# First phase of a hybrid decoder block rebuilt: fifth x buffer, halved weight casts, three PSUM banks, moved v tiles

### Which function is being tuned?

```python
hn = rms_norm(h, norm1_g[l])
proj = hn @ w_in[l]
q, k, v = ...          # 12 heads of 64
u, z = ...             # 4 groups of 64
attn = mixture_of_dilations(q, k, v, slopes)     # windows (128,1), (512,4), (2048,16)
gmlp = chunked_spatial_gating(u, z, sgu_ln_g[l], sgu_ln_b[l], sgu_w[l], sgu_b[l])
mixed = jnp.concatenate([rms_norm(attn, attn_out_g[l]), rms_norm(gmlp, gmlp_out_g[l])], axis=-1)
h = h + mixed @ w_out[l]
hn = rms_norm(h, norm2_g[l])
h = h + jnp.square(jax.nn.relu(hn @ w_ff1[l])) @ w_ff2[l]
return rms_norm(h, final_norm_g)
```

### Which lines change?

- `xt` gets a fifth buffer, placed behind the others; tile `n+5` may be loaded when tile `n` is through. The first x tile is issued ahead of the gain `g1bc`, and `hm` and `gcol` are loaded after step 4.
- h tiles use banks 1, 2 and 3 (`h % 3`), and an h tile waits for the one three before it. The mix now uses bank 0 alone, in two halves: `mix(j, 0)` and `mix(j, 1)` behind the h tiles of quarters 0 and 1 of step `j+3`, each with its own half of `mix_gain`. Before it was one piece in quarter 3 of step `j+2`.
- v of own rows starts in step 2: `OWN_V` gives the own groups 0, 1, 3, 4, 6, 7, 9, 10 to steps 2, 4, 5, 7, 8, 10, 11, 13. In a kv step the v tiles come first. The phase has 14 steps, not 15.
- ScalarE takes `evac_x(n)` ahead of `norm_x(n+3)`; gelu and `z_square` come behind the h tiles of quarter 0, and `z_rs` in quarter 2. VectorE takes `evac_gate` ahead of `evac_uz`, `z_stats` in quarter 1 and `z_scale` in quarter 3.
- GpSimd takes in each step the cast, then `gate_shift` and `gate` of group `J-3`, then `z_center` of group `J-2`. The loads of `wv` come ahead of those of `wk`.
- The casts of `w_ff1` are halves (`cast("w1", i, half)`, 128 rows of 4 KB written). Eight halves, thus w1s 0 to 3, stand in steps 4 to 11; the eight halves of w1s 4 to 7 stand in attention passes 0 to 3, and the 16 casts of `w_ff2` in passes 4 to 11. Each pass has two casts, at the same two points as before.
- The last transposed gate result goes between the first four and the last three fills ahead of attention.

```diff
+    xt.append(place("xt4", [128, 1024], F32))
+    OWN_V = dict(zip([J for J in range(2, 14) if J - 1 in GG_IX or J == 13], GG))
     def h_tiles(J):
         if 0 <= J - 1 < 12 and (J - 1) not in GG_IX:
-            t = [("k", J - 1, m) for m in range(6)] + v(J - 1)
-            return [t[0:4], t[4:7], t[7:11], t[11:14]]
-        if J - 4 in GG_IX:
-            return [v(J - 4)[2 * i:2 * i + 2] for i in range(4)]
+            t = v(J - 1) + [("k", J - 1, m) for m in range(6)]
+            return [t[0:4], t[4:8], t[8:11], t[11:14]]
+        if J in OWN_V:
+            return [v(OWN_V[J])[2 * i:2 * i + 2] for i in range(4)]
...
-        bank = 2 + h % 2
+        bank = 1 + h % 3
...
-    CASTS = [[2 * P, 2 * P + 1] for P in range(5)] + [[5 + P] for P in range(5, 11)] + [[]]
+    CASTS = [("w1", 4 + i // 2, i % 2) for i in range(8)] + [("w2", i, 0) for i in range(16)]
...
-            if a >= 4:
-                sp.wait_ge(ss_done, a - 3)
-                sp.wait_ge(xs_done, a - 3)
-            sp.dma_start(out=xt[a % 4][:], in_=src[row0:row0 + 128, :]).then_inc(xt_in[a % 4], 16)
+            if a >= 5:
+                sp.wait_ge(ss_done, a - 4)
+                sp.wait_ge(xs_done, a - 4)
+            sp.dma_start(out=xt[a % 5][:], in_=src[row0:row0 + 128, :]).then_inc(xt_in[a % 5], 16)
...
+        def cast(what, i, half):
+            if what == "w1":
+                if half == 1:
+                    gp.wait_ge(w1s_out[i], 16)
+                gp.dma_start(out=w1s[i, :, 4 * half:4 * half + 4, :], in_=w_ff1[i, :, 4 * half:4 * half + 4, :]).then_inc(w1s_out[i], 16)
...
-        for J in range(2, 13):
-            j = gated(J)
+        for J in range(2, 14):
             if 4 <= J < 12:
                 gp.wait_ge(ss_done, 4 * J)
-                gp.dma_start(out=w1s[J - 4], in_=w_ff1[J - 4]).then_inc(w1s_out[J - 4], 16)
-            if j is not None:
-                z_center(j)
-                gate_shift(j)
-                gate(j)
+                cast("w1", (J - 4) // 2, J % 2)
+            if mixed(J) is not None:
+                gate_shift(mixed(J))
+                gate(mixed(J))
+            if gated(J) is not None:
+                z_center(gated(J))
...
-            for i in CASTS[P]:
-                gp.wait_ge(bias_done, P * 24 + 14 + 5 * (i - CASTS[P][0]))
+            for i in range(2):
+                gp.wait_ge(bias_done, P * 24 + 14 + 5 * i)
+                cast(*CASTS[2 * P + i])
...
-            if h >= 2:
-                h_left(pe, h - 2)
+            if h >= 3:
+                h_left(pe, h - 3)
...
+            if U == 0:
+                pe.wait_ge(lngm_done, 16)
+                for i in range(3):
+                    h_left(pe, len(HT) - 3 + i)
...
-        for k in PRE:
+        for k in PRE[:4]:
+            fill(k)
+        transpose_g(GG[7])
+        for k in PRE[4:]:
             fill(k)
```

145 lines of the change are left out of this document (76 added, 69 removed).

### What does the profiler show before the change?

One profiled execution on the slowest core, in us unless ns is written; L12 is line 12 of the kernel. 1 busy time (PEld: TensorE's weight loads), 2 busy tenths in 40 slices (PEclk: granted clock), 3 DMA queues, 4 the chain that ended last, 5 costly groups with the idle time before them and its releaser, 6 DMA issues.

```text
span 1933.9 us, 33630 instructions; the slowest of 8 cores (1917.7 to 1933.9 us)
## 1 busy us (share of the span) xinstructions
PE 1746.4 (90%) x11460; PEld 911.7 (47%) x11460; DVE 869.2 (45%) x1226; ACT 876.6 (45%) x1517; POOL 424.9 (22%) x357
## 2 busy tenths in 40 slices
PE   3677876899999997887899999999999999999997
PEld 2344544556556654544444444444444444444443
DVE  3545554348999997988412303214123032140102
ACT  4544453258999998875412313313223032131221
POOL 1212111200000000110322423314234133142330
PEclk9798998999999999998999999999999999999999
DMA  9585856256766577642635464356552643555433
GB/s 214 131 144 141 137 155 123 64 126 150 171 154 144 121 177 176 155 123 65 219 120 183 155 229 152 121 186 228 168 183 108 228 159 134 187 208 180 135 128 114
DMA packets 184132, 299.46 MB, mean 155 GB/s; under 512 B 115360, under 2 KB 134176, under 8 KB 174112
## 3 DMA queue, kind: packets, MB, share of 16 engines
q1 hardware_dynamic: 178176, 265.29, 43.1%
q0 software_dynamic: 5792, 32.02, 11.5%
HBM read 288.40 MB, written 57.67 MB: 179 GB/s over the span
## 4 chain that ended last, share of the span: by engine, by line
PE 68%; ACT 12%; issue 8%; DMA 7%; DVE 4%; ACTq 0%; SPq 0%; DVEq 0%
PE ps L1054 23%; PE ps L968 22%; ACT P L1170 6%; PE ps L948 6%; PE ps L886 5%; PE ps L931 4%; DMA xt<-x_halo 3%; PE ps L1021 2%; DMA xt<-x_own 2%; PE ps L994 2%; ACT acc L1178 2%; PE ps L865 1%; PE ps L880 1%; PE ps L954 1%; ACT junkx L1097 1%
## 5 line engine op out<-in xcount | busy, mean ns | idle before, releaser
L968 PE MATMUL ps<-hn2T,W1b 128*128 128x512 bf16 x2048 | 456.6, 380 | 2.3 <-ACT rl L1218 2.3
L1054 PE MATMUL ps<-W2b,aT 128*128 128x512 bf16 x2048 | 443.3, 379 | 0.0
L760 POOL TENSOR_TENSOR aT<-rl 128x512 bf16<-128x512 f32 x256 | 273.8, 1081 | 529.4 <-ACT rl L1218 529.2
L1054 PEld LDWEIGHTS ps<-W2b,aT 128*128 128x128 bf16 x2048 | 200.4, 98 | 241.6
L968 PEld LDWEIGHTS ps<-hn2T,W1b 128*128 128x128 bf16 x2048 | 199.3, 98 | 240.9 <-issue 5.5
L1170 ACT ACTIVATE P<-ps 128x1024 bf16<-128x1024 f32 x288 | 283.5, 1023 | 32.0 <-PE ps L994 30.7
L1218 ACT ACTIVATE rl<-ps 128x512 f32<-128x512 f32 x256 | 151.3, 597 | 275.7 <-PE ps L968 232.8
L1461 DVE TENSOR_TENSOR h<-h,ps 128x512 f32<-128x512 f32 x64 | 44.0, 688 | 508.8 <-PE ps L1054 508.8
L1224 ACT ACTIVATE junkc<-h 128x512 bf16<-128x512 f32 x64 | 40.3, 630 | 402.8 <-DVE h L1461 396.1
L1420 DVE TENSOR_TENSOR P<-P,wt 128x1024 bf16<-128x1024 bf16 x288 | 205.1, 712 | 24.7 <-ACT P L1170 24.1
L1021 PE MATMUL ps<-P,vaug 128*128 128x128 bf16 (+1 forms) x1920 | 178.9, 233 | 18.7 <-DVE acc L1448 12.9
(11 more groups left out here) (95 smaller groups left out, 1447.2 us busy)
## 6 DMA issues: line engine op xcount, KB each, us to landing
W1b<-w1s SPq DMA_DIRECT2D x64, 1024.0 KB, 8.7
W2b<-w2s SPq DMA_DIRECT2D x128, 512.0 KB, 7.2
vaug<-vrs SPq DMA_DIRECT2D x36, 512.0 KB, 6.2
xt<-x_own SPq DMA_DIRECT2D x32, 512.0 KB, 8.6
h<-x_res SPq DMA_DIRECT2D x32, 512.0 KB, 7.4
out<-ot SPq DMA_DIRECT2D x32, 512.0 KB, 6.3
vrs<-vst SPq DMA_DIRECT2D x12, 768.0 KB, 5.9
xt<-x_halo SPq DMA_DIRECT2D x16, 512.0 KB, 8.5
```

What stands on the lines that cost most here:

```text
L760: gp.tensor_tensor(out=aT[:, f, :], in0=rl[n % 2][:], in1=rl[n % 2][:], op=ALU.mult).then_inc(aT_done, 1)
L968: m = pe.matmul(ps[:, bk, :], lhsT=W1b[w1_buf(n)][:, c, cc * 128:(cc + 1) * 128], rhs=hn2T[T % 2][:, c, :], start=c == 0, stop=c == 7)
L1054: m = pe.matmul(ps[:, blk, :], lhsT=aT[:, f, blk * 128:(blk + 1) * 128], rhs=W2b[n % NW2][:, cc, :], start=g == 0 and cc == 0, stop=g == 7 ...
```

### How long did it take before?

| | us |
|---|---|
| median of 3 runs | 1937.01 (1931.02 to 1944.0) |
| the profiled execution | 1934.94 |
| its span, on core 6, the slowest | 1933.9 |
| spans of the other cores | 1917.7 to 1930.7 |
| TensorE busy | 1746.4 (90%) |
| VectorE / ScalarE / GpSimd busy | 869.2 / 876.6 / 424.9 |
| first transpose of x to first qk matmul, core 6 | 13.0 to 408.3 |
| first to last qk matmul (attention) | 408.3 to 917.3 |

### Faster or slower?

Run time went down by 3.2%.

The changed kernel takes **1874.49 us** (median of 4 runs, 1872.28 to 1882.66), the kernel before 1938.18 beside it (4 runs); the ratio is 0.968, 95% interval 0.964 to 0.973. It is faster by 64 us. The forecast was 81 us and the time 1856, with a range up to 1886. In some executions, whatever the kernel, the four cores of one half of the chip show a lower granted clock and the time is 4 to 13% longer; such executions are left out of every median here.

A forecast was written before the change was run, and what follows sets the result against it. The first phase was held not by TensorE's work but by two stops a cycle, a late x tile and gelu; 68 + 15 + 0 - 2 = 81 us less gives 1856 us, own range 1840 to 1876, 8-in-10 range 1834 to 1886.

The forecast's parts named there:

- The first phase: Steps ahead of attention: a three-step cycle takes 68.4 us, three cycles 205 against 272.9, thus 68 us less.
- Gelu's stop: Kv steps, quarter 1: TensorE stands 2.4 us while ScalarE is away for gelu, z_square and a norm; own steps not at all.
- 2 us for VectorE and small waits: Each first-phase cycle: 2 us, between 0.5 and 6, for VectorE running late in the second own step and small waits.
- The cause of the late x tile: First phase: x tiles take 26.17 us behind two back-to-back casts, whose 33 KB packets take 5.8 us a turn.
- The end and the start: First phase: 15 us less behind the last x tile; 0 at the start, between 8 us less and 8 more.
- Attention: Attention passes: eight more casts there add 2 us, between -1 and +8.
- The signs of being wrong: Changed profile: x tiles landing after 20 us, own steps above 27 us, or attention longer by what a shorter first phase gave.
- the square of mixT in pass 11: Attention's last pass: tile 1's square, held until slot 18's bias, delays the MLP's relu squares; 2 us more.
- Late x tiles: Rival, first phase: x tiles stay late; 1892 us if half the stop remains, 1880 with a third; chance 0.18.
- TensorE's work alone: Rival, first phase: gelu's stop vanishes and VectorE keeps up, three cycles take 191 us; about 1832 us; chance 0.08.
- nothing is gained beyond the end's 15 us: Rival, first phase: ScalarE's order holds TensorE elsewhere, own steps take what they take now; 1924 us; chance 0.04.
- packets of half casts cost what the big ones do: Slower rival, first phase: half-cast packets take 5.8 us each, phase 520 us rather than 396; 2060 us or more; chance 0.02.

The follow-up runs named there:

- b1: The changed kernel with all 16 half casts of w_ff1 in steps 4 to 11, two a step, w_ff2's casts as before; 1865.05 us, ratio 0.958.
- c4: The changed kernel with the earlier kernel's eight full casts of w_ff1, one a step in steps 4 to 11, none in attention; 1868.07 us, ratio 0.963.
- b4: The changed kernel with the first phase's half casts as 64 whole partitions, not half of each partition's row; 1881.92 us, ratio 0.966.
- b2: The changed kernel without the casts of w1s 4 to 7 (MLP reads w1s 0 to 3 twice), w_ff2's casts as before; 1862.61 us, ratio 0.956.
- b3: The changed kernel with attention's half casts of w_ff1 as 64 whole partitions, not half of each partition's row; 1862.19 us, ratio 0.957.
- a0: The changed kernel run again, unaltered, beside the kernel before on the same chip; 1866.98 us, ratio 0.964.
- d2: The changed kernel with ten w_ff1 halves as rows in steps 4 to 13, six contiguous in passes 5 to 10; 1859.39 us, ratio 0.962.
- c1: The changed kernel with four x buffers rather than five; 1876.06 us, ratio 0.971.
- e1: The changed kernel without the casts of w1s 4 to 7, plus a TensorE pause on odd cores before the first qk; 1901.31 us, ratio 0.983.

### Why was the prediction right, and where it was off?

**The first phase: right, with terms that shifted between its steps.** A cycle was to take 68.4 us; it takes 68.9, 68.4 and 68.9. ScalarE's waits for x after 60 us were to be under 5 us and are 0 on seven cores, 0.8 on core 3. TensorE was to stand 2 to 3 us in quarter 1 of kv steps and stands 2.83, 2.67 and 2.66. Inside the cycle the terms were near. Gelu's stop is 2.67 us where 2.4 was put, and the lower clock behind the stops costs 1.8 us where 1 was put. Of the 2 us for VectorE and small waits, 1.24 is a stop at a k tile that VectorE evacuates, also in the kv step, and 0.1 is left for the own steps, which run at 20.0 and 19.5 us where the work had been counted as 19.6 and 20.2. That makes 5.8 us against 5.4; the kv step takes 28.9 us rather than 26.6 because VectorE's share falls there.

The table load bears out what the prediction took from the earlier trace rows: gelu starts 1.30 us after the start of its load, here too (139.35 and 140.65). The load starts 0.01 us after the copy before it ended, and the one behind gelu is followed by the next instruction after 1.29 us. By the drain that the Trainium skill adds in "ScalarE: Activation LUTs", section on what a table load costs, an estimate of the stop would be 2.67 + 2 × 1.38 = 5.4 us; it is 2.67, and the measurement decides.

**The cause of the late x tile: half right.** That casts hold up x is borne out by b1, where two halves stand back to back, and by c4, where one full cast a step brings back landings of 23 to 29 us. That it is the size of the packets is not: b1 has late tiles with packets of 4 KB alone, and b4 tiles in time with packets of 16 KB. After the change, a half cast beside an x tile shows in the DMA queues, 112.8 to 119 us, as

```profile
q0 software_dynamic: 138, 0.52, 74.1%
q1 hardware_dynamic: 221, 0.35, 25.7%
```

16 × 6.2 × 0.741 / 138 = 0.53 us a packet, where 0.39 had been taken; 3.4 to 5.8 us of all engines for a half cast was right, with 16 × 6.2 × 0.741 / 16 = 4.6. The half casts land after 5.8 to 10.9 us on core 2 and after up to 16.2 on others, where under 10 was to be seen; x tiles land after 14.0 at most (27.0 before, on the same core), and after up to 16.7 on core 3. The rule of the Trainium skill that an engine takes turns between queues packet by packet ("DMA: Bandwidth & Descriptors", section on queues, rings and completion order) agrees with b4, where two turns of 1.6 to 1.9 us are under 4 us and x is on time. It doesn't explain b1: eight of an engine's turns at 0.55 us (16 × 21.6 × 0.671 / 418) would be 4.4 us, and x tiles land after up to 26. What holds them up there the runs show only as engines that are busy throughout.

**The end and the start: right.** 16.6 us less against 15, and 6.1 less where 0 was taken, between 8 less and 8 more. In all, 89 us on the slowest core and 82.6 in the mean of the eight, against 83. The first qk was to come at 321 to 335 us; it comes at 318.2 to 324.2.

**Attention: the step that missed.** "The casts cost nothing" was read off passes 1 and 5 of the earlier trace rows, the one with two casts and the other with one. Those are contiguous casts, on cores that stood 12 us apart. The signs of being wrong had asked for attention as long as before to 5 us. The term was 2 us, between -1 and +8; it measured 16 us in the mean and 28 on the slowest core. About 6 of the 16 are the eight casts moved into attention, in the form with rows of 4 KB (523.5 against 517.5 in b2 and 517.9 in b3). One profile each is weak evidence for 6 us, as b4's 527.1 shows, but the mean spans of all executions agree: a0 lies 66.3 us under before, b2 77.1 and b3 75.3. The reason given for the 2 us, the square of mixT in pass 11, wasn't what cost: the passes that grew on core 2 are 0 to 4, 7 and 8, with loads landing late.

The other 10 us were not on the list at all, and their cause is only narrowed down. They appear with the same instructions (b1 against b2), 5.7 of them as a lower granted clock and 4.1 as waits. They go with the way the cores come in: the kernels whose cores enter attention 12 to 22 us apart lose 0 to 4 us (before, b1, c4), those within 3 to 6 us lose 6 to 16 (b2, b3, d2, the changed kernel); c1, 9 us apart, loses 13. That is an order seen over few runs, not a cause shown. A mere coming in step isn't enough, since the odd cores of e1 entered within 3.6 us of one another and lost 2 us. What sets the clock and the waits, and whether the cores share it, stays open; no run spreads all eight cores evenly by a pause.

**The rivals.** Late x tiles (1880 to 1892 us) is what b1 and c4 show when the casts are bigger or more, but in the time it is smaller than I had it: ScalarE's waits of up to 24 us cost the entry 9 to 11 us in the mean. TensorE's work alone isn't reached, since TensorE still stands 3.9 us in each kv step (its three cycles of 63.0 us are 189 us, not 191). That nothing is gained beyond the end's 15 us, and that packets of half casts cost what the big ones do, are both ruled out by the page after. The measured 1874.5 us lies at the upper edge of the forecast's own range, 1840 to 1876. That it stayed inside is in part luck: nothing in the working of that range stood for the 16 us that attention lost.

### What carries over to other kernels?

When a stall is removed, ask what it did for the others: late x tiles also kept the cores apart, and a first phase without them brought the cores into attention within 6 us of one another, where some loads landed late and the granted clock was lower. That the one made the other is likely here, not shown. A background transfer that costs nothing in a trace is free in that form, at that place and beside those neighbours; moving it needs a look at the slowest landing of what it will run beside, not at the mean share of the DMA engines. And where a cast delays a load, try fewer bytes at a time before changing the shape of its packets.

### What was unexpected in the hardware?

- The same attention took 507.7 us or 517.5 in the mean of eight cores, by nothing but what ran ahead of it (b1, b2), and more than half of the difference was granted clock, 0.965 against 0.952.
- A casting DMA of 0.52 MB in whole partitions had 32 packets of 16 KB at 1.6 to 1.9 us (b4), one of 1.05 MB 32 packets of 33 KB at 5.8 us (before, with two such casts queued at once): twice the bytes in a packet, about three times the time.
- A turn of a loop on TensorE that loads one value from SBUF into a register took 51.1 / 64 = 0.8 us, where an estimate had said 0.1 to 0.3.
- Half casts as rows of 4 KB and as whole partitions land alike in attention (medians 6.5 us after the change and 7.6 us in b3, core 2 of each), yet attention is 6 us longer with the first form.
